# Second-block attention with values stationary, gates and branches as rows, and a re-ordered tail

### What does this kernel compute?

```python
def second_block(x, norm_mix, w_in, rel_bias, pool_w, pool_scale, w_branch_a, w_branch_b,
              w_out, norm_ffn, w_gate_up, w_down, norm_final):
    ...
        h = rms_norm(x, norm_mix[l])
        z = h @ w_in[l]
        q = z[..., :ATTN_WIDTH]
        k = z[..., ATTN_WIDTH:2 * ATTN_WIDTH]
        v = z[..., 2 * ATTN_WIDTH:a0]
        u = z[..., a0:a1]
        gate_a = jax.nn.sigmoid(z[..., a1:a2])
        gate_b = jax.nn.sigmoid(z[..., a2:])
        y_a = chunked_rel_attention(q, k, v, rel_bias[l])
        y_b = multiscale_pool(u, pool_w[l], pool_scale[l])
        merged = gate_a * (y_a @ w_branch_a[l]) + gate_b * (y_b @ w_branch_b[l])
        x = x + merged @ w_out[l]
        x = x + swiglu(rms_norm(x, norm_ffn[l]), w_gate_up[l], w_down[l])
    return rms_norm(x, norm_final)
```

### Which lines change?

In the second block's attention VectorE divides the probabilities by their sum before the transposes, and TensorE attends once for a pair of heads, with the values stationary on 64 columns each and the transposed probabilities moving; the result has features on partitions (`yt`), so the transposes of the attended rows fall away.

```diff
             def transpose_probs(n):
-                pe.wait_ge(*((probs, n + 1) if is_b(n) else (exped, n + 1)))
+                pe.wait_ge(*((exped, n + 1) if is_a(n) else (probs, n + 1 if is_b(n) else n - 7)))
...
             def attend(n):
+                if n >= ITEMS1 and n % 2 == 0:
+                    return
                 bank = aux_bank()
...
-                    c = slice((n - ITEMS1) * 64, (n - ITEMS1 + 1) * 64)
-                    nc.tensor.matmul(bank[:, 0:64], pt[:, 0, 0:P], v2[:, 0, c], start=True, stop=True)
-                    nc.tensor.matmul(bank[:, 64:128], pt[:, 0, P:2 * P], v2[:, 0, c], start=True, stop=False)
-                    done = nc.tensor.matmul(bank[:, 64:128], pt[:, 0, 2 * P:3 * P], v2[:, 1, c], start=False, stop=True)
+                    pair_of = (n - ITEMS1) // 2
+                    for k in range(2):
+                        for h in range(2):
+                            v = v2[:, k, P * pair_of + 64 * h:P * pair_of + 64 * h + 64]
+                            done = nc.tensor.matmul(bank[64 * h:64 * h + 64, k * P:TOK], v, pt[:, h, k * TOK:k * P + TOK],
+                                                    start=k == 0, stop=k == 1)
...
+                if n >= ITEMS1:
+                    chain.after(s)
+                    for i in range(TT):
+                        p = pslot(n)[:, i, 0:P * (i + 1)]
+                        done = nc.vector.tensor_scalar(p, p, rs[:, i:i + 1], None, ALU.mult)
+                    done.then_inc(probs, 1)
...
-                    for i in range(TT):
-                        done = nc.vector.tensor_scalar(ya[:, i, h * 64:(h + 1) * 64], bank[:, i * 64:(i + 1) * 64],
-                                                       sm[:, n, 2 + i:3 + i], None, ALU.mult)
+                    done = nc.vector.tensor_copy(yt[:, (n - ITEMS1) // 2, :], bank[:, 0:TOK])
```

```diff
-SUMMED = (6,) + tuple(Q_W2 + c for c in (1, 2, 3, 6, 7, 8, 9, 10, 11))
+SUMMED = (6,) + tuple(Q_W2 + c for c in (1, 2, 3, 6, 7))
...
                 elif s < G_MERGED:
-                    pe.wait_ge(attended, ITEMS)
-                    transpose_group(s, ya, 2 * (s - G_ATT))
-                elif s < G_H2:
                     continue
+                elif s < G_H2:
+                    pe.wait_ge(merged, (s - G_MERGED) // 2 + 1)
+                    transpose_group(s, gates, 2 * (s - G_MERGED))
...
+            q = Q_W2 + 8 + c
+            act.wait_ge(piece_used, 8 * q + 8)
+            if c == 0:
+                act.wait_ge(biased, 32)
+            for i in range(TT):
+                done = nc.scalar.activation(gates[:, i, c * CW:(c + 1) * CW], acc[use_of(q) % 2][i][:], ACT.Sigmoid, scale=r2[:, i:i + 1])
+            done.then_inc(gate_a, 1)
+
+        def sigmoid_b(act, c):
+
+            act.wait_ge(piece_used, 8 * (Q_MIX + 2 * c) + 8)
+            if c:
+                act.wait_ge(merged, c)
+            for i in range(TT):
+                done = nc.scalar.activation(gate_now[:, i, :], acc[(U_MIX + 3 * c) % 2][i][:], ACT.Sigmoid, scale=r2[:, i:i + 1])
+            done.then_inc(gate_b, 1)
...
-            dve.wait_ge(a_sum, 2 * c + 2)
-            y = gates[:, 4 * c:4 * c + 4, :]
-            nc.vector.tensor_tensor(y, msum[:], y, ALU.mult).then_inc(merged_a, 1)
+            dve.wait_ge(piece_used, 8 * (Q_MIX + 2 * c + 1) + 4)
+            y = gates[:, :, c * CW:(c + 1) * CW]
+            nc.vector.tensor_tensor(y, pair[(U_MIX + 3 * c + 1) % 2][:], y, ALU.mult).then_inc(merged_a, 1)
...
                         if half_q == 0:
-                            piece_summed(g % 4, n % 2, hboth, 4 * (j % 4))
+                            piece(g % 4, j == 0, j == 7, acc[n % 2], h_stat, 2 * j)
...
-                            piece_summed(g % 4, n % 2, aboth if j < 4 else bboth, 4 * (j % 2), tiles=8)
+                            piece(g % 4, j % 4 == 0, j % 4 == 3, acc[n % 2], a_stat if j < 4 else b_stat, 2 * (j % 4))
```

```diff
-OUT_V = ((0, 1), (0, 1))
-OUT_S = ((2, 3), (2, 3))
+OUT_V = ((0, 1), (0, 1, 2))
+OUT_S = ((2, 3), (3,))
...
-                    if what == "qa" and j == 7:
+                    if what == "qa" and j in (6, 7):
                         pe.wait_ge(roped, 3 + 2 * (prev - 6))
-                        head_pair(("t", prev, 0), 0)
-                    if b >= 2 and W1[b - 2][0] == "qa" and j == 0:
-                        head_pair(("t", b - 2, 1), 2)
+                        head_pair(("t", prev, j - 6), 2 * (j - 6))
...
+            for half_m in range(2):
+                o = (last_banks[1][3], last_banks[0][0])[half_m][:, 0:CW // 2]
+                cs = slice(half_m * CW // 2, (half_m + 1) * CW // 2)
+                for kt in range(4):
+                    hi, lo = (late_slot(w, late, 6 + kt // 2)[:, kt % 2, cs] for w, late in ((whi, late_hi), (wlo, late_lo)))
+                    sh, sl = f_stat(1)(kt, 1)
+                    nc.tensor.matmul(o, sh, hi, start=kt == 0, stop=False)
+                    nc.tensor.matmul(o, sh, lo, start=False, stop=False)
+                    done = nc.tensor.matmul(o, sl, hi, start=False, stop=kt == 3)
+                done.then_inc(tile_done, 1)
...
-                total(sso[:, i, :], r4[:, i:i + 1], last_var, last_sq, i + 1)
+                dve.wait_ge(last_sq, 5 * i + 4)
+                nc.vector.scalar_tensor_tensor(r4[:, i:i + 1], sso[i][:, 3 + i:4 + i], 1.0 / D, sso_most[:, i:i + 1],
+                                               ALU.mult, ALU.add).then_inc(last_var, 1)
```

More of the change, by code:

```diff
@@ L73 @@
 TURNED = {key: n + 1 for n, key in enumerate(TURNED_ORDER)}
-U_WOUT, U_MIX, U_WO2, U_FF, U_LOOP = 19, 44, 68, 72, 75
+U_WOUT, U_MIX, U_WO2, U_FF, U_LOOP = 19, 40, 52, 56, 59
 U_TAIL = U_LOOP + 6 * LOOPS
@@ L85, in use_of @@
     c = b - Q_W2
-    return 23 if c == 0 else 22 + 2 * c + half if c < 4 else 26 + c if c < 6 else 20 + 2 * c + half
+    return 23 if c == 0 else 22 + 2 * c + half if c < 4 else 26 + c if c < 6 else 20 + 2 * c + half if c < 8 else 28 + c
 BACK = {key: n for n, key in enumerate((b, half) for b in (3, 4, 5) for half in range(2))}
@@ L126 @@
 LATE.update({Q_WO2 + 1 + c: G_H2 + 2 * c for c in range(4)})
-OUT_V = ((0, 1), (0, 1))
-OUT_S = ((2, 3), (2, 3))
+OUT_V = ((0, 1), (0, 1, 2))
+OUT_S = ((2, 3), (3,))
+OUT_PARTS = tuple((0, m * CW, CW) for m in range(4))
+OUT_PARTS += tuple((1, m * CW, CW) for m in range(3)) + ((1, 3 * CW, CW // 2), (1, 3 * CW + CW // 2, CW // 2))
 def dims(ap, *free):
@@ L232, in build @@
         v2 = place("v2", [P, TT, 1024], at=o_r + 16384)
-        ya = place("ya", [P, TT, 1024], at=o_r + 24576)
+        yt = place("yt", [P, 8, TOK], at=o_r + 24576)
         ut = place("ut", [P, 8, TOK], at=o_r + 32768)
@@ L244, in build @@
         winb = place("winb", [P, 2, TOK], at=o_r + 57344 + 6144)
[L245 to L248, removed]
+        rbc2 = place("rbc2", [P, TOK], at=o_r + 49152)
+        gates = place("gates", [P, TT, D], at=o_ybuf)
+        gate_now = place("gate_now", [P, TT, CW], at=o_stg)
         fhi = [place(f"fhi{i}", [P, 4, TOK], F32R, at=o_r + 49152 + 8192 * i) for i in range(2)]
@@ L293, in build @@
         r3 = st[:, 90:92]
-        sso = st[:, 92:100].rearrange("p (i c) -> p i c", c=4)
+        sso = st[:, 92:96], st[:, 102:107]
+        sso_most = st[:, 107:109]
         r4 = st[:, 100:102]
@@ L362, in use_taken @@
                     return post_scaled, b - Q_WOUT + 1
+                if b >= Q_W2 + 8:
+                    return gate_a, b - Q_W2 - 7
                 return block_taken(b, half if (b, half) in TURNED else 1)
             if n < U_WO2:
-                c, k = (n - U_MIX) // 6, (n - U_MIX) % 6
-                return ((gate_b_sum, a_sum, b_sum)[k // 2], 2 * c + k % 2 + 1)
+                c, k = (n - U_MIX) // 3, (n - U_MIX) % 3
+                return ((gate_b, merged_a, merged)[k], c + 1)
             if n < U_FF:
@@ L448, in sigmoid_a @@
         def sigmoid_a(act, c):
-            act.wait_ge(turned, TURNED[Q_W2 + 8 + c, "scaled"])
-            y = gates[:, 4 * c:4 * c + 4, :]
-            nc.scalar.activation(y, y, ACT.Sigmoid).then_inc(gate_a, 1)
+            q = Q_W2 + 8 + c
[12 more added lines that the diff above has]
+            done.then_inc(gate_b, 1)
         def add_halves(dst, p):
             return nc.vector.reduce_sum(dst, pair[p][:].rearrange("p c (s t) -> p c t s", t=TOK), AX)
[L458 to L463, removed]
         def branch_a(dve, c):
             dve.wait_ge(gate_a, c + 1)
-            dve.wait_ge(a_sum, 2 * c + 2)
-            y = gates[:, 4 * c:4 * c + 4, :]
-            nc.vector.tensor_tensor(y, msum[:], y, ALU.mult).then_inc(merged_a, 1)
+            dve.wait_ge(piece_used, 8 * (Q_MIX + 2 * c + 1) + 4)
+            y = gates[:, :, c * CW:(c + 1) * CW]
+            nc.vector.tensor_tensor(y, pair[(U_MIX + 3 * c + 1) % 2][:], y, ALU.mult).then_inc(merged_a, 1)
         def branch_b(dve, chain, c):
@@ L475, in branch_b @@
             dve.wait_ge(merged_a, c + 1)
-            dve.wait_ge(b_sum, 2 * c + 2)
```

(139 more changed lines are left out.)

14 lines of the change are left out of this document (4 added, 10 removed).

### Where does the old version spend its time?

The page is one execution under the profiler, slowest core; times in us unless marked ns, Lnnn a source line. Parts: engine busy times, 40 slices in busy tenths (PEclk is TensorE's granted clock), DMA queues, the critical chain, the costliest instruction groups (busy, mean ns, idle before and its releaser), DMA issues.

```text
span 1778.6 us, 23321 instructions
## 1 busy us (share of the span) xinstructions
PE 1761.4 (99%) x9273; PEld 1499.9 (84%) x9273; DVE 1046.0 (59%) x1295; ACT 814.8 (46%) x1154; POOL 121.2 (7%) x147
## 2 busy tenths in 40 slices
PE   9999999999999999999999999999999999999998
PEld 8998778888888888888888888888888888888886
DVE  6555765455655566667776554554554554555556
ACT  6335575544543544444444454344344344444344
POOL 1004462000000023000000000000000000000000
PEclk9999999999999999999999999999999999999999
DMA  9654443455486545556665556555555555655652
GB/s 310 230 176 130 136 142 120 142 196 196 152 261 191 164 143 160 155 184 189 190 190 189 189 189 213 190 189 189 189 190 187 195 193 180 203 192 178 203 189 95
DMA packets 211404, 324.53 MB, mean 182 GB/s; under 512 B 6144, under 2 KB 104064, under 8 KB 210816
## 3 DMA queue, kind: packets, MB, share of 16 engines
q1 hardware_dynamic: 208384, 319.23, 55.3%
q10 hardware_dynamic: 2944, 4.22, 0.7%
HBM read 321.34 MB, written 2.10 MB: 182 GB/s over the span
## 4 chain that ended last, share of the span: by engine, by line
PE 94%; DVE 2%; issue 2%; POOL 1%; ACT 1%; DMA 0%; SPq 0%; POOLq 0%; ACTq 0%; DVEq 0%
PE acc L521 19%; PE acc L523 19%; PE acc L522 19%; PE acc L561 15%; PE acc L562 7%; PE acc L549 2%; PE acc L550 2%; PE acc L548 2%; PE aux L699 1%; PE acc L535 1%; PE acc L537 1%; PE acc L536 1%; PE aux L631 1%; PE aux L895 1%; PE scores L650 1%
## 5 line engine op out<-in xcount | busy, mean ns | idle before, releaser
L1497 DVE TENSOR_TENSOR wlo<-raw,whi 128x1024 fp32r<-128x1024 f32 x583 | 719.1, 1234 | 623.0 <-ACT whi L1119 621.8
L1119 ACT ACTIVATE whi<-raw 128x1024 fp32r<-128x1024 f32 x583 | 616.9, 1060 | 684.9 <-PE acc L523 456.2
L521 PE MATMUL acc<-whi,hboth 128*128 128x512 f32 x824 | 322.5, 391 | 0.0
L523 PE MATMUL acc<-whi,hboth 128*128 128x512 f32 x824 | 320.9, 389 | 0.0
L522 PE MATMUL acc<-wlo,hboth 128*128 128x512 f32 x824 | 320.6, 389 | 0.0
L561 PE MATMUL acc<-hboth,whi 128*128 128x512 f32 x832 | 293.9, 398 | 0.0
L562 PE MATMUL acc<-hboth,wlo 128*128 128x256 f32 x832 | 231.4, 278 | 0.0
L561 PEld LDWEIGHTS acc<-hboth,whi 128*128 128x128 f32 x832 | 156.1, 188 | 36.8 <-issue 1.7
L523 PEld LDWEIGHTS acc<-whi,hboth 128*128 128x128 f32 x824 | 154.7, 188 | 32.5
L521 PEld LDWEIGHTS acc<-whi,hboth 128*128 128x128 f32 x824 | 154.7, 188 | 32.4 <-issue 1.0
L522 PEld LDWEIGHTS acc<-wlo,hboth 128*128 128x128 f32 x824 | 154.7, 188 | 31.6
(11 more groups left out here) (305 smaller groups left out, 2355.0 us busy)
## 6 DMA issues: line engine op xcount, KB each, us to landing
raw<-w_in SPq DMA_DIRECT2D x112, 1024.0 KB, 5.5
raw<-w_gate_up SPq DMA_DIRECT2D x88, 1024.0 KB, 5.0
raw<-w_down SPq DMA_DIRECT2D x44, 1024.0 KB, 5.1
raw<-w_out SPq DMA_DIRECT2D x32, 1024.0 KB, 5.1
raw<-w_branch_a SPq DMA_DIRECT2D x8, 1024.0 KB, 5.4
raw<-w_branch_b SPq DMA_DIRECT2D x8, 1024.0 KB, 5.4
raw<-w_in SPq DMA_DIRECT2D x7, 512.0 KB, 9.0
xt<-x_t SPq DMA_DIRECT2D x8, 256.0 KB, 7.9
```

What stands on the lines that cost most here:

```text
L521: nc.tensor.matmul(banks[i][:], sh, hi, start=start, stop=False)
L523: done = nc.tensor.matmul(banks[i][:], sl, hi, start=False, stop=stop)
L1119: nc.scalar.activation(whi[:, j % 4], raw[:, j // 2, 2 * (j % 2):2 * (j % 2) + 2, :], ACT.Copy).then_inc(hi_ready, 1)
L1497: nc.vector.tensor_tensor(wlo[:, j % 4], raw[:, j // 2, 2 * (j % 2):2 * (j % 2) + 2, :], whi[:, j % 4].bitcast(F32), ALU.subtract).then_in ...
```

### How fast was the old version?

| what | before |
|---|---|
| median of three runs | 1781.68 us |
| the profiled execution | 1780.86 us |
| its span | 1778.6 us |
| TensorE matmul busy | 1761.4 us (99%) |
| VectorE busy | 1046.0 us (59%) |
| ScalarE busy | 814.8 us (46%) |
| GpSimd busy | 121.2 us (7%) |
| granted TensorE clock, mean | 0.999 of full speed |
| HBM traffic, mean | 182 GB/s |

### What did the forecast say?

TensorE, busy 99% of the span, was taken to bound the kernel. Gates -4.9 and +1.7, attention -5, tail -1.5 and small waits -0.8 made -10.5 us, about 1771 us, range 1766 to 1776.

### Faster or slower?

Change in run time: -0.35%.

The kernel takes 1775.52 us (median of seven runs, 1774.20 to 1776.29) against 1781.68 us before: 6.2 us less, a ratio of 0.9965 with a 95% interval of 0.9955 to 0.9974. The profiled execution after took 1776.08 us, its span is 1774.0 us, 4.6 us shorter than the span before.

A forecast was written before the change was run, and what follows sets the result against it.

The forecast's parts named there:

- gates: Twelve blocks of gates and branches taken as rows, -4.9 us; transposing merged rows, less dropped transposes of attended rows, +1.7 us.
- attention: Second block's eight pairs of heads: 1.74 us for two attends becomes 0.86 to 1.3 us; -5 us, between -3.5 and -7.
- tail: End of the kernel: ScalarE's second output chunk, 0.72 us, goes to VectorE, last add and square half as wide; -1.5 us.
- small waits: Earlier rope steps and other small waits of TensorE across the kernel: about -0.8 us.
- The prediction's rival, transposes that wait for the scaled probabilities: Scaling on VectorE holds TensorE 1 us in each of sixteen items, attends gain nothing: 1792 us; chance of slower 0.02.

### Why was the prediction right in its direction and too large in its sum?

The forecast was 1771 us; 1775.5 us were measured, inside the range of 1766 to 1776 and near its upper end. A gain of 10.5 us was forecast and 6.2 came. The gates came out as forecast; the misses all went the same way, about 2.2 us in the attention, 1.1 in the tail and 0.6 in the small waits. That the time still lies in the range, 0.5 us from its end, is owed to the width of the range, and in part to luck: the seven runs reach from 1774.20 to 1776.29 us.

**The main cause of the gain is the attention.** The kernel before with the new attention alone took 1776.92 us, 4.8 of the 6.2 us less: 2.8 us between the first scores and the pool products, and 1.74 us for transposes of the attended rows that are no longer needed. The kernel before with the gates and branches as rows alone took 1780.25 us, 1.4 us less, the rest of the gain.

**Gates: forecast -4.9 us for twelve blocks taken as rows and +1.7 us net for transposes; this held.** With the gates and branches as rows alone, a block of 22.20 us became one of 21.78 us. Between the second pool products and the output product the kernel after gained 2.18 us, where nine and a half blocks at 0.42 us less 1.74 us give 2.2. The 37 us of VectorE's work that went, its sums above all, bought no time.

**Attention: forecast -5 us, measured -2.8. This is the step that failed, and in its size only.** It put 1.74 us, all that was left of a pair's 14.35 us beside weight products, scores and transposes, down to the pair's two attends (an attend is the product of the probabilities with the values). TensorE's order of time shows what they really held. The kernel before, around one attend (start us, us, engine, line, operation):

```profile
623.99 0.29 PE L562 MATMUL acc<-hboth,wlo 128*128 128x256 f32 x1
624.11 0.33 PE L702 MATMUL aux<-v,pt 128*128 128x64 f32 x2
624.28 0.39 PE L703 MATMUL aux<-v,pt 128*128 128x64 f32 x2
624.50 0.39 PE L704 MATMUL aux<-v,pt 128*128 128x64 f32 x2
624.70 0.48 PE L561 MATMUL acc<-hboth,whi 128*128 128x512 f32 x1
625.01 0.28 PE L562 MATMUL acc<-hboth,wlo 128*128 128x256 f32 x1
625.13 0.40 PE L561 MATMUL acc<-hboth,whi 128*128 128x512 f32 x1
625.36 0.28 PE L562 MATMUL acc<-hboth,wlo 128*128 128x256 f32 x1
```

The kernel after, around the attend of a pair:

```profile
602.81 0.39 PE L531 MATMUL acc<-wlo,hboth 128*128 128x512 f32 x1
603.04 0.39 PE L532 MATMUL acc<-whi,hboth 128*128 128x512 f32 x1
603.36 0.87 PE L722 MATMUL aux<-pt,v 128*64 128x256 f32 x8
604.16 0.50 PE L530 MATMUL acc<-whi,hboth 128*128 128x512 f32 x1
604.50 0.40 PE L531 MATMUL acc<-wlo,hboth 128*128 128x512 f32 x1
```

From start to start an attend before holds the array for 624.70 - 624.11 = 0.59 us, so a pair holds it for 1.18 us and not 1.74. The other 0.56 us stand in the four pieces between, which take about 2.9 us each rather than the 2.775 of a block without attention. In each, the first weight product behind f32 work is followed after 0.31 us (624.70 to 625.01) where the next is followed after 0.23 (625.13 to 625.36); these four restarts make 0.32 us, and the rest of the pieces runs a little slower too. The change leaves the pieces as they are, but for one restart of 0.08 us that goes in each pair. The attend after holds the array for 0.80 us and starts 0.09 us late behind the last product of the piece (603.36 against 603.04 + 0.23), which the attend before does not (624.11 is 623.99 + 0.12). That saves 0.29 us a pair, 0.37 us with the restart. From scores to scores, four of six pairs' periods shrank by 0.35 to 0.44 us, the fifth by 0.54, and the sixth, in which TensorE waits for VectorE only in the kernel after, by 0.06: 2.8 us in eight pairs, not 5. A second error hid part of the first: by the forecast the new form was to take about 1.1 us a pair (1.74 less 5/8), and it takes 0.89 us with its late start.

Whether the two heads overlap on the halves of the array the forecast left open, between 0.86 us and, without overlap, about 1.3 us. They do overlap: the eight instructions take 0.80 us side by side, and 1.44 us with both heads put on one half, where the kernel took 4.0 us longer. The Trainium skill, "TensorEngine Tiling (Array Packing)", section "When to Use Tiling", lists this exchange of the two operands, with two column tiles, for a moving operand of 64 columns or fewer; this case agrees, at 1.44 / 0.80 = 1.8.

**The prediction's rival, transposes that wait for the scaled probabilities, came in two places only.** At 1 us in each of sixteen heads it would have ended at 1792 us. VectorE scales 32 tiles in 12.4 us altogether, and TensorE's transposes were late behind it in two places, by 0.18 and 0.23 us. The kernel before had one delay behind VectorE in that stretch, 0.23 us, which is gone.

**Tail: forecast -1.5 us, measured -0.4.** The narrower last add and square bring the last factor forward by 0.45 us. All three profiled kernels with the new tail take 787.63 us from the output product to that factor, the three with the old tail 788.07 to 788.10. Giving ScalarE's second output chunk to VectorE brings nothing, although the chain before ends with it: from the first issue of those chunks to the end there are 1778.6 - 1774.18 = 4.42 us before and 1774.0 - 1769.50 = 4.50 us after. The rate of the DMA is the likely reason: the last tile is 1.05 MB, and at the 385 GB/s or so that the DMA row shows while it is written that is 2.7 us, in both kernels. No run moved the chunk alone.

**Small waits: forecast -0.8 us, measured about -0.2 by 300 us.** Some of the waits did go: up to 235 us the kernel after had gained 1.6 us (0.16 us of it because the first transfer ended earlier, at a time that lies between 11.24 and 11.98 us in the six profiles). But the query heads' transposes, now one step apart, use the same bank of PSUM: the second finds there the heads of the first, which ScalarE takes out only at its step of the next block, and TensorE waits about 1.04 us for that in each of two blocks. With those transposes put back alone the scores of a late pair, at 300 us, came 1.42 us earlier and the span was 1.4 us shorter.

**The clock, not in the forecast.** In the profiled execution 2.0 us were lost at the start of the second block, at a granted clock of 0.51, in code that is the same in both kernels. It fits that the spans of the two profiled executions differ by only 4.6 us where the medians differ by 6.2: among executions of equal mean granted clock the spans differ by 6.3 to 6.6 us (medians; at 0.999, 1778.6 against 1772.1, at 0.997, 1780.6 against 1774.0). It is no effect of the change that any run shows. In 22 executions of the kernel before the mean clock goes from 0.999 down to 0.997 as well, and the span from 1778.3 to 1780.8 us. And of six profiled kernels, the one before, the one with the attention alone and the one with both heads on one half kept 1.00 there, and the three others fell to 0.5 for 3 to 6 us.

### What carries over to other kernels?

A residual of a period is not the cost of the work that one means to replace: read the slot of that work from start to start in TensorE's order of time, and count the slower first instruction behind each change to other work apart, since most of that stays. Before a step is moved ahead, look which bank it writes and when that bank is emptied; here two steps that had stood apart met at one, and 1.4 us of small gains went. At the end of a kernel, see how long the last stores take from their first issue before work is moved among the engines that feed them: here that stretch was 4.4 to 4.5 us whichever engine scaled the chunk. Where the granted clock differs between executions, compare executions of equal clock: the cost of the early transposes, 1.2 to 1.8 us, shows there and hardly in the medians.

### What did the runs show of the hardware that was not expected?

The granted clock can fall in one execution and not in another behind the same short wait. Between two waits, of 1.73 and about 0.6 us, TensorE did only a few transposes; behind that the clock was 0.51 for 5.8 us in the kernel after, and 1.00 in the kernel with the attention alone, with 1.48 of 4.00 us busy. The cost was between nothing and 2.1 us (in the kernel with the query heads put back the same two marks, at 298.32 and 499.62 us, lie 201.30 us apart, against 199.16 in the kernel before). The Trainium skill, "TensorE: Matmul & The Clock Gate", section "What's actually happening", has the throttled clock as the default that activity lifts, with 1.2 and 2.4 GHz as the two levels; the levels agree, 0.51 and 1.00 here. What decides in which execution the clock falls behind this wait stays open; no kernel was run that fills the wait with work.

A change from f32 to fp32r products has a price that no single row shows: the first fp32r product of 512 columns behind a group of f32 ones is followed after 0.31 to 0.34 us instead of 0.23. Whether the type makes it, or the weight loads around the change, no run separates.
